# Attention inside a two-block kernel: where VectorE reads the head sums, where it makes the first rests, and how far the projection runs ahead of the scores

### Which function is being tuned?

```python
proj = h @ w_in                                   # qa, ka, va, qb, kb, vb
# 4 differential heads: two maps each, 128 wide values
s = einsum(q, k) * Dh ** -0.5 + bias[dist];  s = where(dist >= 0, s, -inf)
p = softmax(s);  a = p[map 0] - lam * p[map 1];  oa = a @ va
oa = rmsnorm_2(oa, subln_gain) * (1.0 - lam0)     # over the 128 columns of a head
# 8 dilated heads: softmax weights times the number of windows that hold the key
ob = dilated_attention(qb, kb, vb, rel_bias)
x = x + concat([oa, ob]) @ w_out
```

### Which lines change?

The read of the head sums is split from `sub_step` into `sub_mean`, which VectorE does first in its step. In the first step `ahead` is called after each eviction instead of once behind both, so each rest is made as its slab's turn comes. `blocks_before` counts four blocks beyond the slab's end instead of one, so three more projection blocks stand before each unit's scores; in the dilated heads, where a unit has two blocks, the evictions of line 1649 and the end of the projection come one step earlier, and so do the steps from `O_FROM` on that fill with the output projection.

```diff
+QK_AHEAD = 4
@@ vector_program
-        def sub_step(i):
+        def sub_mean(i):
             if 2 <= i <= 8 and i % 2 == 0:
                 c = i // 2 - 1
                 v.wait_ge(sm["sub_mm"], c + 1)
                 ve.tensor_scalar(qk_t[:, DIFF_HEADS + c, :], banks_of["sub", c][:], 1.0 / P, EPS, ALU.mult, ALU.add).then_inc(sm["sub_var"], 1)
+
+        def sub_step(i):
             if 10 <= i < 18:
...
         for n in range(len(units) + UNITS_AHEAD):
             later = []
+            sub = n - UNITS_AHEAD - SUB_FROM
+            sub_mean(sub)
             if n < len(units):
                 while n_blocks < blocks_before(n):
...
                     if n_blocks % KT == 0 and n_blocks // KT < len(qk_order):
-                        later.append(slab_of["qk", qk_order[n_blocks // KT]])
+                        if n == 0:
+                            ahead(slab_of["qk", qk_order[n_blocks // KT]])
+                        else:
+                            later.append(slab_of["qk", qk_order[n_blocks // KT]])
                     n_blocks += 1
-                if n == 0:
-                    ahead(later.pop())
                 unit_bias(n)
             if 2 <= n <= len(units) + 1:
                 unit_weights(n - 2)
-            if n >= UNITS_AHEAD and units[n - UNITS_AHEAD][0] > DIFF_HEADS:
-                sub_step(next(subs, 99))
+            sub_step(sub)
             for k in later:
                 ahead(k)
@@ blocks_before
-        return min(len(QK_PAIRS) * 2 * KT + 1, int((pair + 1 + share) * 2 * KT) + 1)
+        return min(len(QK_PAIRS) * 2 * KT + 1, int((pair + 1 + share) * 2 * KT) + QK_AHEAD)
+    SUB_FROM = min(n for n in range(len(units)) if units[n][0] > DIFF_HEADS)
```

More of the change, by code:

```diff
@@ L1637, in sub_step @@
                                             ALU.mult).then_inc(sm["sub_out"], 1)
-        subs, n_blocks, qk_order = iter(range(20)), 0, [n for pair in QK_PAIRS for n in pair]
+        n_blocks, qk_order = 0, [n for pair in QK_PAIRS for n in pair]
         for n in range(len(units) + UNITS_AHEAD):
             later = []
+            sub = n - UNITS_AHEAD - SUB_FROM
+            sub_mean(sub)
             if n < len(units):
```

### Where does the old version spend its time?

The page is one execution under the profiler, slowest core; times in us unless marked ns, Lnnn a source line. Parts: engine busy times, 40 slices in busy tenths (PEclk is TensorE's granted clock), DMA queues, the critical chain, the costliest instruction groups (busy, mean ns, idle before and its releaser), DMA issues. The chain is left out here.

```text
span 2643.0 us, 31827 instructions
## 1 busy us (share of the span) xinstructions
PE 2552.2 (97%) x12221; PEld 2151.6 (81%) x12221; DVE 1870.6 (71%) x3424; ACT 976.0 (37%) x1313; POOL 567.5 (21%) x431
## 2 busy tenths in 40 slices
PE   5999899999999999999999999999999988999997
PEld 3887699899999888888888887888887655788886
DVE  7997899798994888888888887554333757544423
ACT  3233333336773333333333335323223433323321
POOL 0000155551001444444433432000020202000000
PEclk8999999999999999999999999999999999999999
DMA  7522544746667999999999992222332311223221
GB/s 283 181 88 97 192 130 139 151 153 219 238 226 269 309 334 326 333 333 333 356 396 390 385 373 96 96 96 96 96 111 95 86 43 40 96 96 96 96 96 47
DMA packets 165879, 503.14 MB, mean 190 GB/s; under 512 B 17313, under 2 KB 60961, under 8 KB 163937
## 3 DMA queue, kind: packets, MB, share of 16 engines
q1 hardware_dynamic: 102320, 304.60, 34.0%
q0 software_dynamic: 39648, 140.30, 15.4%
q10 hardware_dynamic: 23760, 56.22, 5.8%
HBM read 458.15 MB, written 42.89 MB: 190 GB/s over the span
## 5 line engine op out<-in xcount | busy, mean ns | idle before, releaser
L347 PE MATMUL bank<-h_hi,w_hi 128*128 128x512 f32 (+1 forms) x2336 | 876.1, 375 | 23.8 <-DVE h_lo L1169 9.7
L349 PE MATMUL bank<-h_hi,w_lo 128*128 128x512 f32 (+1 forms) x2336 | 858.9, 368 | 0.0
L348 PE MATMUL bank<-h_lo,w_hi 128*128 128x512 f32 (+1 forms) x2336 | 858.6, 368 | 0.0
L1134 DVE TENSOR_TENSOR w_lo<-raw,w_hi 128x1024 fp32r<-128x1024 f32 x423 | 519.0, 1230 | 367.1 <-ACT w_hi L730 364.0
L730 ACT CAST w_hi<-raw 128x1024 fp32r<-128x1024 f32 x480 | 502.5, 1049 | 624.1 <-PE bank L349 567.9
L347 PEld LDWEIGHTS bank<-h_hi,w_hi 128*128 128x128 f32 x2336 | 442.6, 189 | 89.8 <-issue 21.6
L348 PEld LDWEIGHTS bank<-h_lo,w_hi 128*128 128x128 f32 x2336 | 442.3, 189 | 52.6 <-issue 1.0
L349 PEld LDWEIGHTS bank<-h_hi,w_lo 128*128 128x128 f32 x2336 | 441.4, 189 | 53.1
L347 PE MATMUL bank<-w_hi,act_hi 128*128 128x512 f32 x768 | 303.4, 395 | 3.1 <-DVE act_lo L1450 2.7
L349 PE MATMUL bank<-w_hi,act_lo 128*128 128x512 f32 x768 | 299.4, 390 | 0.0
L348 PE MATMUL bank<-w_lo,act_hi 128*128 128x512 f32 x768 | 299.3, 390 | 0.0
(11 more groups left out here) (242 smaller groups left out, 2752.9 us busy)
## 6 DMA issues: line engine op xcount, KB each, us to landing
raw<-expert_u_dram SPq DMA_DIRECT2D x128, 512.0 KB, 4.7
raw<-expert_v_dram SPq DMA_DIRECT2D x128, 512.0 KB, 9.1
raw<-ffn_gate_up_dram SPq DMA_DIRECT2D x88, 512.0 KB, 3.3
raw<-w_in_dram SPq DMA_DIRECT2D x52, 512.0 KB, 3.3
raw<-ada_w_dram SPq DMA_DIRECT2D x48, 512.0 KB, 5.1
g_scratch<-stage ACTq DMA_DIRECT2D x12, 2048.0 KB, 6.7
g_tile<-g_scratch SPq DMA_DIRECT2D x16, 1536.0 KB, 17.1
raw<-ffn_down_dram SPq DMA_DIRECT2D x44, 512.0 KB, 3.3
```

The lines of the kernel that those rows point to most:

```text
L347: te.matmul(out, a_hi, b_hi, start=start, stop=False)
L348: te.matmul(out, a_hi, b_lo, start=False, stop=False)
L349: te.matmul(out, a_lo, b_hi, start=False, stop=stop).then_inc(sm["blocks"], 1)
L1134: ve.tensor_tensor(w_lo[:, k % SPLIT_SLOTS, :], raw[:, i % RAW_SLOTS, :], w_hi[:, k % SPLIT_SLOTS, :].bitcast(F32), ALU.subtract).then_inc ...
```

### What were the times without the change?

| | before |
|---|---|
| time, median of 3 | 2637.68 us (2637.46 to 2643.11) |
| profiled execution | 2644.83 us, span 2643.0 us |
| PE busy | 2552.2 us (97%) |
| DVE (VectorE) busy | 1870.6 us (71%) |
| ACT (ScalarE) busy | 976.0 us (37%) |
| POOL (GpSimd) busy | 567.5 us (21%) |

### Did it help?

Run time went down by 0.55%.

| | before | after |
|---|---|---|
| time, median of 5 | 2642.42 us (2637.46 to 2643.11) | 2626.33 us (2625.5 to 2627.57) |
| ratio after to before | | 0.9945, 95% interval 0.9932 to 0.9957 |
| profiled execution | 2644.83 us, span 2643.0 us | 2626.74 us, span 2624.9 us |
| PE busy | 2552.2 us | 2544.7 us |
| DVE busy | 1870.6 us | 1872.7 us |

The account below looks back on a forecast made before the run. In the attention TensorE was taken as busiest, with VectorE bounding only at the sub-norm reciprocals. Reads 9, rests 3 and lead 3 us sum to 15, less 2 for returning waits: 13 us less, 2625 us, range 2616 to 2633.

Parts of the forecast that it names:

- Reads of the head sums: Attention: read first, TensorE's 5.1 us of waits for the head-sum bank go; counted 5 us waits, 4 us clock.
- First step's rests: First attention step: rests made between evictions remove TensorE's 2.0 us wait; with 1.4 us of clock, 3 us.
- Lead: Attention scores: three more blocks (nine matmuls, 2.1 us) cover most of 7.8 us waiting for slab evictions; counted 3 us.
- return in full as another wait: Scores' 4.7 us wait for eviction, taken to lie where VectorE's reciprocals bound, returns as another wait.
- 2 us for waits that return: Attention: 2 us taken off the 15 us sum for waits that come back behind VectorE.
- a starved end of the attention: Reciprocal steps and last four units lack filler: TensorE idles 5 us more, lower clock for 20 us, 2645 us; slower 0.03.

### Why was the prediction right, and where its steps were off?

The forecast was 2625 us, 13 us less; measured were 2626.3 us, a ratio of 0.9945 (0.9932 to 0.9957), that is 14.5 us less. That the time itself was hit to 1.3 us is in part luck: the forecast started from a median of 2637.68 us, and with two more executions the kernel before stands at 2642.42; what the mechanism has to answer for is the difference, 14.5 us against 13. The main cause is the place of the head-sum reads: put back behind the unit's work in the otherwise changed kernel, they cost 8.7 us of the 14.5 (some 4 us either way).

**Reads of the head sums, forecast at 9 us (5 of waits, 4 of clock).** The mechanism was right, and so was the size as long as the other two parts are there. TensorE turns the weights of a unit into a bank that the head sum of an earlier step still held, and VectorE emptied it only after the bias and the weights of its step. With the read first, the four waits (2.4, 0.2, 2.4 and 0.2 us) are gone. The stretch between the first squares and the first reciprocal is 39.6 us in place of 49.2 with this change alone. All four kernels measured with the reads last take 49.0 to 49.2 us in that stretch, and all four with the reads first 37.8 to 39.6. That about half of it is clock is seen in the rows too: before, the slices of 5 us from 2130 to 2145 us had granted clocks of 0.80, 0.50 and 0.68, which lack 5.1 us, and the versions with the reads first have 1.00 there. Timed alone, however, the reads gave 5.5 us (interval 2.9 to 8.5), not 9. The trace shows 2 us of the difference: TensorE came earlier to the stretch where VectorE's reciprocals (1.74 us each) set the pace, and waited longer for the last eviction (5.4 us in place of 4.7), and the part behind the attention was 1.4 us longer by its clock. Some of the rest is that the 9 us were read from a trace of an execution 2.8 us slower than the median of the kernel before (2642.0 us); how much of it, the runs can't say.

**First step's rests, forecast at 3 us.** Right: made between the evictions and with nothing else changed, they give 3.4 us (interval 1.1 to 6.1), by the 2.0 us wait for the first rest and 1.7 us of clock behind it.

**Lead, forecast at 3 us by four blocks that cover an eviction.** The size, 3 us, lies between what it gives alone (0.8) and what it costs taken out (4.7); the mechanism was wrong in most places. In the first four heads, the differential ones, each step has four blocks of the projection with either lead; the lead only shifts which four. The waits at the heads' starts are set by VectorE, which is still at the step before (at the first of them it begins the eviction at 2042.87 us, while TensorE's last matmul before the wait ends at 2043.15), and stayed at 0.46 to 0.58 us; covering them was a wrong step of the prediction. Only where the lead is given to the dilated heads alone do three more blocks really come in, before the first dilated head's scores, and there the wait of 0.58 us is gone. What works is that in the dilated heads, with two blocks a step, the evictions come one step earlier: the waits of 0.96 us and of 4.7 us became none and 1.8. The prediction had the larger of these, 4.7 us, return in full as another wait; 2.9 us of it went, and only 0.7 us came back as waits for VectorE's weights. With the lead in those heads alone the kernel takes as long as the changed one (ratio to the kernel before 0.9937 against 0.9945). I had also not counted that the lead puts 2.1 us of matmuls before the first scores, which shows as 2.0 us more up to the first squares of a head; the stretches behind hold as many fewer. Alone the lead is worth nothing that can be told (0.9997, interval 0.9987 to 1.0008); taken out of the changed kernel it costs 4.7 us (some 5 us either way; against the kernel with the lead in the dilated heads alone, measured beside it, 5.9 us with no overlap of the executions).

**The sum.** I added the parts as if they were independent and took off 2 us for waits that return. The parts alone sum to 9.7 us, the whole is 14.5, so they seem to help each other by about 5 us; this is an estimate from four ratios whose intervals are about 3 us each way, some 6 us for the difference, so it is not clear of noise. Reads and rests together gave 9.8 us (5.5 and 3.4 alone), lead and rests together 5.8 (0.8 and 3.4 alone): what help there is lies mostly between the reads and the lead. The traces show one term of it. Between the first squares and the first reciprocal the lead takes 1.6 to 1.8 us of idle time from TensorE in either company. With the reads first the stretch gets 1.8 us shorter by that. With the reads last it stays at 49.1 us, because in both traces with the lead the clock fell behind both waits for head sums and lost 6.8 to 6.9 us there, against 5.1 us in the two without it. In the stretch of the reciprocals the lead gives 5.5 us in place of 3.4, of which about 1 us is the difference between two traces. Whether the order of the reads brings about the clock's part or it only fell so, one trace of each doesn't show.

**The other side.** The forecast named a starved end of the attention as the way to be slower, at 2645 us. Its own terms (5 us of waits, and 20 us at half the clock, which lose 10) on top of 2625 give 2640. It did not come: from the last scaling of the heads to the last rest took 24.8 us before and 23.4 after. A pair of blocks of the output projection, six matmuls at 0.23 us or 1.4 us, had stood in one of the last steps and now stands in an earlier one, ahead of a place where TensorE had waited 0.56 us for VectorE's weights; that wait is gone.

**Given back.** The part behind the attention is 1.4 us longer in the changed kernel's trace. It begins with the same wait of 2.05 us in both kernels; behind it the first 5 us ran at 1.00 before and at 0.66 after. So it is the clock behind a wait that both have. Whether the change brings it about is open: it took 415.3 to 415.4 us in all four traces with the reads first, 413.9 us in the two with reads last and one block of lead, and 418.1 to 418.2 us in the two with reads last and four, but that is one trace of each.

### What carries over to other kernels?

When an in-order engine frees a buffer that another engine waits for, put that instruction at the front of its step if its input was finished a step ago. Here VectorE was busy 8.25 of 20 us about the longest such wait, and no new wait as long as the removed ones took their place before the reciprocals (the longest there was 0.98 us). Add to a wait of TensorE what the clock may cost behind it: here 1.7 to 5.1 us on top of waits of 2.0 to 2.4 us, or nothing. And try the parts of a change both alone and taken out: the lead looked worthless alone (0.8 us) and was about a third of the gain in company (4.7 us of 14.5), though these two numbers have some 3 and 5 us of noise.

### What did the runs show of the hardware?

Whether the clock falls behind a wait can't be told from the wait's length. The kernel before waits twice for 2.37 us: behind the first (at 2133.86 us) its matmuls took 0.63 us instead of 0.39, behind the second (at 2155.17 us) the clock stayed at 1.00:

```profile
2135.00:2140.00 5.00, 5.00 (x9) 2.39 (x9) 0.35 (x1) 1.08 (x2) 0.00 (x0) 0.50 0.00 0
...
2155.00:2160.00 5.00, 4.83 (x19) 2.92 (x20) 1.53 (x8) 1.67 (x4) 0.62 (x2) 1.00 0.00 0
```

In the kernel with only the first rests made between the evictions, the same two waits stand in the trace, and it is the other way round: 1.00 behind the first, 0.50 behind the second.

```profile
2130.00:2135.00 5.00, 5.00 (x19) 2.62 (x18) 2.34 (x8) 2.44 (x6) 1.88 (x4) 1.00 0.06 20
...
2145.00:2150.00 5.00, 4.17 (x11) 3.07 (x12) 0.68 (x2) 1.10 (x2) 0.00 (x0) 0.50 0.00 0
```

Behind the attention, too, the last stretch took from 413.9 to 418.2 us over the eight traces, with no slice below 1.00 up to 2620 us in the two shortest. That executions of one and the same kernel differ in this shows in 30 executions of the kernel before, taken beside the experiments: the five with a mean granted clock of 0.989 took 2637.25 to 2637.89 us, the fourteen with 0.986 took 2642.33 to 2644.95 us. So a difference of two single traces can be several us off. The two levels are those that the Trainium skill gives (TensorE: Matmul & The Clock Gate, Part 1: The HAM clock gate), 1.2 and 2.4 GHz: the slices behind these waits stand at 0.50 and 1.00. It says there, too, that for one kernel the number of matmuls at the lower clock when it starts varies from run to run; the runs here show such a variation in the mean clock of whole executions (0.986 to 0.989), but don't single out the start.
